# Hybrid decoder step on eight cores: the last value tile moves ahead of the lifts, key tiles run one step ahead of the scan

### What does this kernel compute?

```python
def _layer(x, pos, past_k, past_v, conv_buf, s0, lam_init, ...):
    h = _rms(x, w_norm)
    proj = h @ w_in
    aq, ak, av, az, bq, bk, bv, bz, bb, ba, ga, gb = jnp.split(proj, _split_points(), axis=-1)
    aq = _rope(_rms(aq, a_qn), pos)          # per 64-wide sub-key
    ak = _rope(_rms(ak, a_kn), pos)
    ...
    k_all = concatenate([past_k, ak]); v_all = concatenate([past_v, av])   # sample rows only
    o_a = _diff_attend(aq, k_all, v_all, pos, k_pos, lam)
    o_a = _rms(o_a, a_subln) * (1.0 - lam_init) * jax.nn.silu(az)
    qkv, new_buf = _short_conv(concatenate([bq, bk, bv]), conv_buf, conv_w)
    bq, bk, bv = ...                             # bq and bk with unit length
    beta, gdec = sigmoid(bb), -exp(a_log) * softplus(ba + dt_bias)
    o_b, s_new = _gdn_chunked(bq, bk, bv, beta, gdec, zeros)   # triangular solve, then a scan over chunks
    o_b = _rms(o_b, b_onorm) * jax.nn.silu(bz)
    y = sigmoid(ga) * (o_a @ w_up_a) + sigmoid(gb) * (o_b @ w_up_b)
    return x + y @ w_out, ak, av, new_buf, s_new
```

### What does the change do?

- TensorE: all of value tile 7 runs before the first lift; key tile 0 is cut into four pieces, one after each lift stage; key tile t + 1 runs beside scan step t (before: key tile t); the transposes of the rotated keys of tile t come one step later instead of two; the AZ chunk of the own tile (`own_units`) runs beside scan step 7.
- ScalarE: six of the eight AK weight units are split before the evacuation of value tile 7, the other two among the lifts; three AV units are split ahead of the last tanh.
- VectorE: the convolution of blocks 4 to 7 is no longer a closed `evac`, `conv_taps`, `conv_silu` for each block, but has the scores and inversion steps between its parts; the score steps among the inversion are spaced by four. The late pages are multiplied in place. `mean_groups` of the keys comes one step earlier.
- GpSimd: the key pages 12 and 15 go to two buffers of their own (`BN`, `prod`), page 12 as soon as `BN` has been copied, 13 to 15 behind the last products; the first value page goes to the ring behind page 13's reduction. The load of the inverse waits for page 12's reduction, as it writes to `BN`.

```diff
@@ -47,7 +47,7 @@
 SCORED = 4
 PAIRED = 9
 LATE = 12
-SCORE_STEPS = (10, 12, 14, 17, 20, 23, 27)
+SCORE_STEPS = (8, 12, 16, 20, 24, 28)
 EPS = 1e-6
 LAM_INIT = 0.2
...
@@ -301,7 +301,23 @@
 
     def products(g):
 
+        if g >= LATE:
+            return page_buffer(g)
         return t2f if g % 2 and g < PAIRED else prod[:]
+
+    def key_slot(g):
+
+        return {LATE: 2, LATE + 1: 0, LATE + 2: 1, LATE + 3: 3}.get(g, g % PAGE_RING)
+
+    def page_buffer(g):
+
+        slot = key_slot(g)
+        return pages[:, slot, :] if slot < PAGE_RING else (BN, prod[:])[slot - PAGE_RING]
+
+    def page_landed(engine, g):
+
+        slot = key_slot(g)
+        engine.wait_ge(s[f"page_in{slot}"], 16 * sum(key_slot(e) == slot for e in range(g + 1)))
 
     def PT_bank(h, g):
 
@@ -419,6 +435,7 @@
         sp.wait_ge(*once("x_inv"))
         load(xd_dram.rearrange("e b i k -> (e b) (i k)"), XB, "xd_st")
         sp.wait_ge(s["xd_st"], 16)
+        sp.wait_ge(s["page_red"], LATE + 1)
         for b in range(4):
             load(Xc[32 * b:32 * b + 32], xd_dram[:, b].rearrange("e i k -> i e k"), "xc_in")
...
@@ -511,9 +528,10 @@
 
             if count:
                 po.wait_ge(s[freed], count)
+            slot = key_slot(g) if name == "cache_k" else g % PAGE_RING
             nc.gpsimd.indirect_dma_start(
-                pages[:, g % PAGE_RING, :], None, a[name],
-                bass.IndirectOffsetOnAxis(ap=ridx[:, g:g + 1], axis=0)).then_inc(s[f"page_in{g % PAGE_RING}"], 16)
+                page_buffer(g) if name == "cache_k" else pages[:, slot, :], None, a[name],
+                bass.IndirectOffsetOnAxis(ap=ridx[:, g:g + 1], axis=0)).then_inc(s[f"page_in{slot}"], 16)
 
         po.wait_ge(*once("qmean_ready"))
...
@@ -538,7 +552,7 @@
                 po.wait_ge(*once("q2_done"))
             nc.gpsimd.tensor_tensor(products(g).rearrange("p (a n) -> p a n", a=TPR), pages[:, g % PAGE_RING, :].rearrange("p (a n) -> p a n", a=TPR),
                                     each(qB[:], TPR), ALU.mult).then_inc(s["page_mul"], 1)
-            if g + PAGE_RING < GATHERS:
+            if g + PAGE_RING < LATE:
                 gather("cache_k", g + PAGE_RING, "page_mul", g + 1)
 
         def mask(c):
@@ -561,9 +575,16 @@
             score(g)
         for k in range(KD):
             weights_lo(po, nc.gpsimd, AV, k)
-        for g in range(SCORED, GATHERS):
+        for g in range(SCORED, LATE):
             score(g)
-        gather("cache_v", 0, "page_mul", GATHERS - PAGE_RING + 1)
+            if g == LATE - 3:
+                po.wait_ge(*once("bn_used"))
+                gather("cache_k", LATE, None, 0)
+            elif g == LATE - 2:
+                gather("cache_k", LATE + 1, "page_mul", LATE - 1)
+        gather("cache_k", LATE + 2, "page_mul", LATE)
+        gather("cache_k", LATE + 3, "page_red", LATE)
+        gather("cache_v", 0, "page_red", LATE + 2)
         for k in range(KD):
             weights_lo(po, nc.gpsimd, AK, k)
 
@@ -571,7 +592,12 @@
         po.wait_ge(*once("qlmean_ready"))
         power(rq, mq, half[:, 0:4], "ql_ready")
 
-
+        def key_scale(t):
+
+            po.wait_ge(s["kmean_t"], t + 1)
+            power(grs, gsq, half[:, 0:8], "krs_t")
+
+        key_scale(0)
         po.wait_ge(*once("skmean_ready"))
         power(sgr, sgq, half[:, 0:2], "skrs_ready")
...
@@ -584,8 +610,8 @@
                 if g < GATHERS:
                     gather("cache_v", g, "v_used", g - PAGE_RING + 1)
                     g += 1
-            po.wait_ge(s["kmean_t"], t + 1)
-            power(grs, gsq, half[:, 0:8], "krs_t")
+            if t < OWN:
+                key_scale(t + 1)
 
         po.wait_ge(*once("gomean_ready"))
...
@@ -716,8 +742,9 @@
         tap3(5)
         tanh(5)
         tap3(6)
+        weights_hi(AV, 0, 3)
         tanh(6)
-        weights_hi(AV, 0, RIDING)
+        weights_hi(AV, 3, RIDING)
         tap3(7)
         weights_hi(AV, RIDING, KD)
...
@@ -775,25 +802,24 @@
 
                 act.wait_ge(*once("gcO_ready"))
                 nc.scalar.activation(rv, hbank(2), ACT.Exp).then_inc(once("egO_ready")[0], 1)
-            if t == 6:
-                lift(0, 0)
-            if t == 7:
-                lift(0, 1)
-
-                for b in range(4):
-                    r = slice(32 * b, 32 * b + 32)
-                    ins = nc.scalar.activation(LTe[r, :, r], Yc[r], ACT.Copy)
-                ins.then_inc(once("yd_done")[0], 1)
-                for i, (stage, G) in enumerate(((1, 0), (1, 1), (2, 0))):
-                    weights_hi(AK, 2 * i, 2 * i + 2)
-                    lift(stage, G)
+            if t == OWN:
+                weights_hi(AK, 0, RIDING)
             value_tile(t)
             if t <= 4:
                 scale_values(2 * t - 1)
-        lift(2, 1)
         for G in range(2):
-            weights_hi(AK, RIDING + G, RIDING + G + 1)
-            lift(3, G)
+            lift(0, G)
+        for b in range(4):
+            r = slice(32 * b, 32 * b + 32)
+            ins = nc.scalar.activation(LTe[r, :, r], Yc[r], ACT.Copy)
+        ins.then_inc(once("yd_done")[0], 1)
+        weights_hi(AK, RIDING, RIDING + 1)
+        for G in range(2):
+            lift(1, G)
+        weights_hi(AK, RIDING + 1, KD)
+        for stage in range(2, 4):
+            for G in range(2):
+                lift(stage, G)
         sample_row(AK)
 
...
@@ -802,20 +828,26 @@
             act.wait_ge(s["r_done"], t + 1)
             nc.scalar.activation(KT[:, :, tile(t)], hbank(5), ACT.Copy).then_inc(s["kt_evac"], 1)
 
+        def key_evac(t):
+
+            act.wait_ge(s["kt_ready"], t + 1)
+            if t:
+                act.wait_ge(s["krot_done"], t)
+            nc.scalar.activation(ksrc[t % 2], bank(t % 2), ACT.Copy, scale=rstd[:, t:t + 1])
+            nc.scalar.activation(rb, bank(t % 2), ACT.Square, scale=rstd[:, t:t + 1]).then_inc(s["k_evac"], 1)
+
+        key_evac(0)
         for t in range(NT):
-            if t >= 2:
-                keys_T(t - 2)
+            if t:
+                keys_T(t - 1)
 
             act.wait_ge(s["k2t_mm"], t + 1)
             nc.scalar.activation(k2T[:, :, tile(t)], hbank(4), ACT.Copy).then_inc(s["k2t_evac"], 1)
             if t == OWN:
                 act.wait_ge(s["ws_done"], NT)
                 nc.scalar.activation(rv, hbank(3), ACT.Copy).then_inc(once("wn_ready")[0], 1)
-            act.wait_ge(s["kt_ready"], t + 1)
-            if t:
-                act.wait_ge(s["krot_done"], t)
-            nc.scalar.activation(ksrc[t % 2], bank(t % 2), ACT.Copy, scale=rstd[:, t:t + 1])
-            nc.scalar.activation(rb, bank(t % 2), ACT.Square, scale=rstd[:, t:t + 1]).then_inc(s["k_evac"], 1)
+            if t < OWN:
+                key_evac(t + 1)
             if t == 2:
                 act.wait_ge(*once("scx_ready"))
...
@@ -907,6 +938,8 @@
         def evac(f):
 
             dve.wait_ge(s["f_ready"], f + 1)
+            if f > 1:
+                dve.wait_ge(s["conv_done"], f - 1)
             V.tensor_tensor(ub[:, f % 2, PAD:PAD + SEQ], feature_psum(f), rstdB, ALU.mult).then_inc(s["u_evac"], 1)
 
...
@@ -1104,13 +1137,18 @@
                 query_conv()
             if c == 4:
                 query_silu()
-        conv(4)
+        evac(4)
         scores(0)
+        conv_taps(4)
+        evac(5)
+        conv_silu(4)
+        scores(1)
+        conv_taps(5)
 
         def invert_start():
 
             dve.wait_ge(s["bn_in"], 16)
-            V.tensor_copy(BP, BN3)
+            V.tensor_copy(BP, BN3).then_inc(once("bn_used")[0], 1)
             link(V.memset(XB, 0.0))
             link(V.memset(XB[:, 0:1024:33], 1.0))
...
@@ -1127,22 +1165,29 @@
 
 
         invert_start()
-        for j in range(31):
-            if j == 1:
-                conv(5)
-                scores(1)
-            if j == 3:
-                scores(2)
-            if j == 4:
-                conv(6)
-                scores(3)
-            if j == 9:
-                conv(7)
+        conv_silu(5)
+        evac(6)
+        scores(2)
+        invert(0)
+        conv_taps(6)
+        invert(1)
+        scores(3)
+        conv_silu(6)
+        invert(2)
+        evac(7)
+        invert(3)
+        invert(4)
+        conv_taps(7)
+        invert(5)
+        invert(6)
+        conv_silu(7)
+        for j in range(7, 31):
             if j in SCORE_STEPS:
                 scores(SCORED + SCORE_STEPS.index(j))
             invert(j)
 
-        scores(LATE - 1)
+        for g in range(SCORED + len(SCORE_STEPS), LATE):
+            scores(g)
         dve.wait_ge(*once("qgram_ready"))
         for h in range(AH):
             ins = V.scalar_tensor_tensor(QK[:, h, :], hbank(2)[:, h, :], s2[:, OWN, h:h + 1], QK[:, h, :], ALU.mult, ALU.mult)
@@ -1151,10 +1196,9 @@
         V.tensor_scalar(mq, mq, 0.25, EPS, ALU.mult, ALU.add).then_inc(once("qlmean_ready")[0], 1)
 
         for g in range(LATE, GATHERS):
-            dve.wait_ge(s[f"page_in{g % PAGE_RING}"], 16 * (g // PAGE_RING + 1))
```

(95 more changed lines are left out.)

### What did one profiled run look like?

The page is one execution under the profiler, slowest core; times in us unless marked ns, Lnnn a source line. Parts: engine busy times, 40 slices in busy tenths (PEclk is TensorE's granted clock), DMA queues, the critical chain, the costliest instruction groups (busy, mean ns, idle before and its releaser), DMA issues.

```text
span 503.0 us, 9750 instructions; the slowest of 8 cores (493.1 to 503.0 us)
## 1 busy us (share of the span) xinstructions
PE 443.9 (88%) x3595; PEld 305.4 (61%) x3595; DVE 277.6 (55%) x542; ACT 162.5 (32%) x327; POOL 141.1 (28%) x110
## 2 busy tenths in 40 slices
PE   0899999889899928999299999999689999999997
PEld 0677673668778615887167888788453444443453
DVE  1983378607787777887510486655424766630220
ACT  2950263256521133441087222212211333422010
POOL 0000100385683248874015412344310110010000
PEclk9999999989999978999669899999969999999999
DMA  7971006571123024435403401444595999902001
GB/s 170 274 209 57 29 0 166 170 232 33 17 59 108 20 79 127 127 126 166 127 22 108 147 0 49 146 143 137 144 307 116 280 283 288 312 8 61 2 2 43
DMA packets 30703, 61.61 MB, mean 122 GB/s; under 512 B 11448, under 2 KB 11840, under 8 KB 30656
## 3 DMA queue, kind: packets, MB, share of 16 engines
q1 hardware_dynamic: 26048, 44.20, 30.8%
q0 software_dynamic: 4608, 16.78, 10.4%
HBM read 58.31 MB, written 2.67 MB: 121 GB/s over the span
## 4 chain that ended last, share of the span: by engine, by line
PE 63%; DVE 16%; DMA 7%; issue 6%; ACT 5%; POOL 1%; DVEq 0%; SPq 0%; ACTq 0%; POOLq 0%
PE ps L1410 20%; PE ps L1815 9%; PE ps L1403 5%; DVE big L917 3%; PE ps L1896 3%; PE ps L1875 3%; DVE sc L1073 3%; PE ps L1433 2%; DMA wraw<-in_w_chunks 2%; DMA pages<-in_cache_v,ridx 2%; DMA big<-in_xT 2%; PE ps L1704 2%; DMA pages<-in_cache_k,ridx 2%; PE ps L1561 2%; PE ps L1674 2%
## 5 line engine op out<-in xcount | busy, mean ns | idle before, releaser
L502 POOL TENSOR_TENSOR sm<-sm,half 128x8 f32<-128x8 f32 (+3 forms) x18 | 23.0, 1278 | 170.6 <-DVE sm L935 75.0
L1410 PE MATMUL ps<-whi,xhi 128*128 128x512 f32 x128 | 56.8, 444 | 9.6 <-POOL wlo L367 9.6
L1410 PE MATMUL ps<-xhi,whi 128*128 128x512 f32 x128 | 53.8, 420 | 8.5 <-DVE wlo L367 8.5
L1410 PE MATMUL ps<-wlo,xhi 128*128 128x512 f32 x128 | 51.8, 405 | 0.0
L1410 PE MATMUL ps<-whi,xlo 128*128 128x512 f32 x128 | 51.5, 402 | 0.0
L1410 PE MATMUL ps<-xhi,wlo 128*128 128x512 f32 x128 | 51.0, 398 | 0.0
L1410 PE MATMUL ps<-xlo,whi 128*128 128x512 f32 x128 | 50.8, 397 | 0.0
L367 POOL TENSOR_TENSOR wlo<-wraw,whi 128x512 fp32r<-128x512 f32 x24 | 32.1, 1359 | 32.2 <-ACT whi L617 32.2
L1410 PEld LDWEIGHTS ps<-whi,xhi 128*128 128x128 f32 x128 | 25.0, 195 | 20.2 <-issue 16.6
L917 DVE SCALAR_TENSOR_TENSOR big<-vmem,cst,big 128x1024 f32<-128x1024 f32 x24 | 32.5, 1353 | 7.9 <-ACT utail L640 6.1
L1410 PEld LDWEIGHTS ps<-xhi,whi 128*128 128x128 f32 x128 | 24.8, 194 | 16.0 <-issue 11.7
(11 more groups left out here) (366 smaller groups left out, 851.4 us busy)
## 6 DMA issues: line engine op xcount, KB each, us to landing
wraw<-in_w_chunks SPq DMA_DIRECT2D x48, 256.0 KB, 3.3
wmem<-in_w_chunks SPq DMA_DIRECT2D x16, 512.0 KB, 12.3
big<-in_xT SPq DMA_DIRECT2D x8, 512.0 KB, 9.0
wraw<-in_w_chunks SPq DMA_DIRECT2D x8, 512.0 KB, 7.3
big<-in_w_out SPq DMA_DIRECT2D x8, 512.0 KB, 7.7
big<-in_w_up_b SPq DMA_DIRECT2D x4, 512.0 KB, 12.0
xmem<-in_w_up_a SPq DMA_DIRECT2D x4, 512.0 KB, 10.8
ld_dram<-big SPq DMA_DIRECT2D x32, 16.0 KB, 1.5
```

The lines of the kernel that those rows point to most:

```text
L502: return nc.gpsimd.tensor_tensor(dst, src, n, ALU.pow).then_inc(signalled(signal), 1)
L1410: ins = T.matmul(dst, left[u], right[v], start=first and i == 0, stop=last and i == 2, **more)
```

### What were the times without the change?

| what | value |
|---|---|
| time, median of 3 (lowest, highest) | 508.12 us (504.79, 508.73) |
| time of the profiled execution | 504.51 us |
| span of its slowest core (core 4) | 503.0 us |
| spans of the eight cores | 493.1 to 503.0 us |
| PE busy in the span | 443.9 us (88%) |
| DVE, ACT, POOL busy | 277.6, 162.5, 141.1 us |
| chain that ended last, by engine | PE 63%, DVE 16%, DMA 7%, issue 6%, ACT 5% |
| 241.0 to 250.5 us: PE busy, granted clock | 0.19 us, 0.61 |
| 250.5 to 258.0 us: PE busy, granted clock | 7.47 us, 0.50 |
| matmuls of 512 columns in value tile 7, start to start | 0.23 us |
| page gathers, 225 to 372 us, to landing: least, median, most | 3.8, 4.3, 9.6 us |
| 285 to 343 us (the scan): PE busy, granted clock | 58.00 us, 1.00 |
| 355 to 372 us: PE busy, granted clock | 10.14 us, 0.72 |

### What happened to the run time?

Faster: a run takes 2.6% less time than it did.

| kernel | median of its runs (lowest, highest) | against the kernel before, 95% interval |
|---|---|---|
| before | 508.43 us (504.79, 509.32) | |
| changed | 494.18 us (493.71, 495.36) | 0.9739 (0.9695 to 0.9782) |
| changed, repeated beside the last experiments | 495.33 us (494.79, 496.93) | 0.9768 (0.9738 to 0.9798) |

The change makes the kernel 2.3 to 2.6% faster, 12 to 13 us.

A forecast was written before the change was run, and what follows sets the result against it. TensorE was taken as the bound, with two holes, before the lifts and at the scan's end. Terms 4.5 + 2 + 3 + 2 + 1 + 3 = 15.5 us, less 2.5, took 13 us off 508: 495 us, range 487 to 504.

The forecast's parts named there:

- The hole ahead of the lifts: Between value and lifts: TensorE stands 9.3 us for the transposed inverse, paid twice through a lower clock.
- 4.5 us by filling it: Before the lifts: the rest of value tile 7, 15 matmuls with sample units, fills half the hole, 4.5 us.
- 2 us by earlier pages: Before the transposed inverse: with four buffers the late page gathers start earlier, 2 us.
- 1 us by the value blocks: Convolutions: VectorE's waits for ScalarE, 5.8 and 5.3 us, partly fill with scores; TensorE sees about 1 us.
- AK splits and clock: Behind the first hole: splits made before the lifts and key units filling gaps give 3 us, the clock 2 us.
- this chain: Behind the first hole: ScalarE's copies, GpSimd's split of the AK weights and a weight transfer of 3.05 us.
- The end of the scan: Last scan steps: AZ units fill 3 of the 6.9 us TensorE waits; earlier weight loads meet more gathers.
- the slower case: Scan end: gathers take 9 us instead of 4, stalling steps; longer GpSimd queue delays inverse; 514 us; chance of slower 0.06.
- The discount of 2.5 us: Whole sum: 2.5 us taken off the 15.5 us for waits that reappear, leaving 13 us.

The follow-up runs named there:

- the last experiments: Changed kernel with value blocks 4 to 7 in old order (0.9787), and changed kernel with value tile 7 cut up among the lifts (494.81 to 511.89 us, no ratio).
- the repeat: The changed kernel itself, unaltered, run again on another chip against the kernel before: 495.33 us, ratio 0.9768.

### Why was the prediction right in the sum and wrong in its parts?

**What made the kernel faster.** The largest single part, 6 to 9 of the 12 to 13 us, is the order of the sample-row matmuls in the own chunks. Before, the four column-tiled matmuls of the sample row (small ones, each on 32 columns of the array) followed nearly every weight unit, six trips a chunk from full-width matmuls and back; now they come four units at a time, two trips. A chunk takes 9.23 instead of 10.46 us on core 5. With this order alone put back the kernel took 1.5 to 1.8% longer and its median span grew by 6.3 us, all of it behind the first attention scores; with this order alone put into the kernel before, it became 1.1% faster. The moves of value tile 7, the splits, the key tiles, the blocks and the pages, with the AZ chunk in the scan, all together and without it, are worth 0.8% (0.4 to 1.3), 4 us. Beside it the two ratios leave them 1.2 to 1.5%, 6 to 7 us with about 4 us either way; but the median core, over the runs that the ratios use, spans 488.5 us with the new order alone and 487.9 to 488.6 us with the whole change. So what they add beside the new order is open: 6 to 7 us on the slowest core, nothing that can be seen on the median one.

The Trainium skill, page "TensorEngine Tiling (Array Packing)", section "Tiling Modes", says: "Changing tiling mode (not just tile) drains the TensorE". The trace is in line with it, as the trips cost 0.31 us each with no idle time recorded; that a drain is what fills it was not measured.

**The predicted time.** 495 us were forecast and 494.18 measured, but that is luck: two errors cancel. The step that failed first: the prediction said that no matmul is removed and took all of the gain from holes. It had no term for the regrouped sample rows, though the diff shows them (`if k % 4 == 3`) and the trace of the kernel before shows the trips; nothing in this part of the kernel idles, so a reading by waits alone passes it over.

**The hole ahead of the lifts (4.5 us by filling it, 2 us by earlier pages, 1 us by the value blocks).** The hole closed: TensorE had waited 9.3 us for the transposed inverse on the slowest core (6.9 to 7.8 on the others) and no longer waits for it. The earlier pages did what was forecast: from the scaling of the QK block to the transposed inverse it takes 14.0 us instead of 16.1, with the value blocks in their old order too, and with a scaling that is 1.0 us earlier the inverse comes 3.1 us earlier (244.1 against 247.2). But the lifts start only 1.1 us earlier, with the five units of tile 7 behind them, because a new wait of 4.8 to 6.6 us over the cores, for the scaled QK block, stands ahead of value tile 6. The first value tile is 7.5 us earlier, and that lead ends in this wait: with the old block order the same kernel measured 0.9787 against 0.9768. The 1 us forecast for the value blocks is thus an amount that can't be seen; the difference measured is 1 us with 3 us either way.

**AK splits and clock (3 and 2 us).** On six of the eight cores about 2 of these 5 us came. There it takes 26.5 us from the first lift to the first scan step (27.1 in the median before), and the stretch holds eleven key units instead of four key and five value units; the two more are worth 1.4 us, by an estimate of six matmuls at the 0.23 us that a matmul of value tile 7 takes. On the other two cores, the slowest one among them, the same stretch takes 33.5 us, at a mean granted clock of 0.64 instead of 0.87. The forecast had the clock give 2 us back; on the core that sets the time it cost 7 against the six. ScalarE's copies, which the forecast had on this chain, are still on it. They are now four in a row between the first and the second lift stage, and TensorE ran out of work beside them. In the chain of core 5 (start, duration, what):

```profile
251.74 1.06 ACT big L814
252.80 0.01 issue
252.81 0.72 ACT big L814
...
256.02 0.63 ACT whi L643
...
258.61 5.56 PE ps L1670 x64
```

The same core in the stretches from 255 to 269 us (length, busy times of PE, PEld, DVE, ACT and POOL, granted clock, DMA share, GB/s):

```profile
255.00:262.00 7.00, 5.03 (x56) 4.43 (x53) 0.00 (x0) 6.83 (x11) 2.18 (x2) 0.89 0.01 2
262.00:269.00 7.00, 7.00 (x60) 5.84 (x59) 0.00 (x0) 1.12 (x3) 0.34 (x1) 0.62 0.26 75
```

TensorE idles for 2 us and then runs at a mean granted clock of 0.62, which is the lower of its levels, 1.2 GHz, for most of the 7 us and 2.4 GHz for the rest: the low clock was moved behind the second stage and not removed. The slowest core, core 0, idled for 1.4 us already ahead of the second stage, and stayed at the lower level for longer:

```profile
251.00:255.00 4.00, 2.62 (x201) 2.27 (x200) 0.00 (x0) 3.94 (x5) 0.00 (x0) 1.00 0.13 47
255.00:262.00 7.00, 7.00 (x55) 6.08 (x52) 0.00 (x0) 5.44 (x10) 2.54 (x2) 0.55 0.02 4
262.00:269.00 7.00, 7.00 (x46) 5.84 (x45) 0.00 (x0) 1.14 (x3) 0.00 (x0) 0.50 0.24 74
269.00:276.00 7.00, 7.00 (x54) 6.50 (x53) 0.00 (x0) 2.39 (x5) 1.02 (x2) 0.50 0.02 2
```

In the repeat one core did the same (34.1 us), again the slowest. Why these cores and not the others is open. With tile 7 back among the lifts this part lost 1.9 us on core 5; timed, that was inconclusive.

**The end of the scan (3 us).** The chunk hid its whole 9.2 us: taken out of the scan, the median span grew by 10.2 us. But the last value page is used 8.4 us later than before, so the scan with AZ in it gained about 1 us on the same order of sample rows (the scores start at 374.5 us, and at 375.7 with the regrouping alone). The mechanism was in the forecast as the reason for 3 instead of 6.9 us, and its size was underrated: the loads are issued 11 us earlier, and on core 5 the last three gathers take 12.7, 10.2 and 7.4 us to land instead of 4.8, 4.3 and 4.5. It is also what the slower case was built on, gathers of 9 instead of 4 us. That half of it came for three gathers; its other half, a later inverse, did not, and the AZ units filled the waits. The 6.9 us read as this hole were those of the slowest core; the other seven had 2.0 to 3.8 us.

**The discount of 2.5 us** for waits that reappear was far too small. The terms added up to 15.5 us, and the parts that they speak of are worth 4 us, or 6 to 7 by the ratios beside the new order of the sample rows. So 8 to 11.5 us were lost: in the new wait for QK (4.9 us), in the stretch of the lifts (3 us that didn't come, and 7 us more on the slowest core) and to the pages.

### What carries over to other kernels?

Where TensorE never idles, look at what it alternates between: small column-tiled matmuls between full-width ones cost 0.31 us for each trip here, so gather them in groups as far as the buffers allow. When a stage is brought forward, follow it to the next thing that it must wait for, and find which transfers its earlier end sets off; here 7.5 us of lead ended in one wait, and eight loads started a step earlier made the page gathers late. A sum that comes out right is no proof of its terms: put each back alone, and look at the median core beside the slowest one.

### What was unexpected of the hardware?

- A trip from full-width to column-tiled matmuls and back costs 0.31 us, worked out from chunks of 10.46 and 9.23 us, without a gap in TensorE's records.
- Eight 512 KB weight loads issued within 8 us took 16.3 us to land at the median with page gathers among them (11.2 us in the kernel before). With such loads held back to about 351 us, the gathers ahead of them landed in 3.9 to 6.2 us and the two issued with them in 6.6 to 15.8 us (cores 4 to 7); TensorE's longest wait for a page was 5.0 to 12.6 us over the eight cores.
- The same instructions under another granted clock spread the cores: in the changed kernel it takes six cores 26.5 us from the first lift to the first scan step, at a mean clock of 0.87, and two cores 33.5 us, at 0.64. The first lift starts within 4.8 us over the cores (244.1 to 248.9) and the first scan step within 9.6 (270.6 to 280.2).
